# Sample states of a gated DeltaNet layer: multiplied one by one through six buffers in an unused tile, instead of all at once from sixteen

## Chip, cores, metric

One Trainium2 chip, all 8 cores of it. Each core runs the same program on its own share of the batch: one prompt sequence and 16 sample sequences. The metric is the device time in microseconds (us) of the slowest core.

## What is computed

One inference step of a two-layer decoder: a gated DeltaNet mixer, a gated convolutional feed-forward (ConvFFN), a pooling mixer, a second ConvFFN, a final norm. The prompt side has 16 meta tokens and 2048 tokens for each core; the sample side has 16 sequences of 8 tokens. The change is in the sample side of the delta rule. Each sample sequence brings an old state S0 of 8 heads x 128 x 128 (512 KB in float32), and with a chunk of 8 tokens the reference does one step for it:

```python
def step(S, blk):
    U_c, W_c, A_c, qd_c, kd_c, gt_c = blk
    v_new = U_c - jnp.einsum('bhid,bhde->bhie', W_c, S)
    o = jnp.einsum('bhid,bhde->bhie', qd_c, S) + jnp.einsum('bhij,bhje->bhie', A_c, v_new)
    S = S * gt_c[..., None, None] + jnp.einsum('bhid,bhie->bhde', kd_c, v_new)
    return S, o
```

The old state is used twice: in bfloat16 as a matmul operand (W S and qd S), and in float32 for the updated state that is written out.

## The kernel before, in words

The sequence is cut into six tiles of up to 384 columns (`TILES`); the last one, tile 5, holds 256 prompt columns and the 128 sample columns (16 sequences x 8). Activations lie transposed, with features on the partitions. All five engines run programs written out by hand, and every order is fixed when the program is built.

For each tile k the main work has three parts. "A": the output projection (O), the first ConvFFN's up-projection (44 steps, called U0 here) and down-projection (D0, 18 steps). "B": 32 mix slots, in which the pooling mixer of tile k is computed beside the input projection of tile k+2. "C": the second up-projection (U1, 44 steps) and down-projection (D1, 18 steps). Beside this main work runs the chunk work of the next tile, a list of small steps (`chunk_schedule`); `weave` deals it out over the main steps, about one after each. In the list a tile's jobs are its chunks of up to 128 columns, and each job has "A" steps (triangular inverse, ending in w0 and w1) and "B" steps. The list of tile 5 has two prompt jobs and then the sample job. It is dealt out over part C of tile 3 and parts A, B and C of tile 4. For tile 4 part B has no input projection (there is no tile 6), so only the pooling mixer stands there.

The B steps of the sample job are `B_S` (line 238). Before the change they are: c0 to c15, in which GpSimd issues one load for each sequence's old state, with a cast from float32 to bfloat16, into sixteen buffers `SS16` (line 2197; they lie in regions of the arena that the chunk work has just left, so c0 waits until the sample job's A steps are over); eight empty steps i0 to i7; u0 to u3, two heads each, in which TensorE takes a PSUM bank (ring `R_SB`, banks 4 to 7), puts in the term of `V` and `Tt` (line 1982) and adds 32 matmuls of 16 columns, one for each head and sequence (line 1986). u0 first waits for `rec16`, the count of all sixteen loads (line 1979). ScalarE and VectorE empty each bank (lines 2075 and 2142). vt to ot1 then finish the outputs, and s0.0 to s15.1 compute the updated states through six float32 buffers `SS32`: SyncE loads the old state (line 2242), GpSimd multiplies it by the decay (line 2207), TensorE and VectorE add to it (lines 2014 and 2156), SyncE stores it (line 2235). The first three of those buffers lie in `xT[0]` (line 467), the tile of activations that no tile uses after tile 3; the other three lie in the arena.

SyncE also loads all weights of this stretch from a bfloat16 copy in memory (line 743), six pieces ahead of TensorE, in one queue with the state transfers. GpSimd multiplies the two halves of the ConvFFN (line 1403), squares for the norms (line 837) and adds window sums of the pooling mixer (line 1525). A norm is 8 matmuls over the squares (line 851), a logarithm and an exponential on ScalarE (lines 857, 859), and 8 multiplications on VectorE (line 865). The pooling mixer's map is line 1640, its residual line 1590.

`Sig` and `Eng` are thin helpers: `mark` counts a semaphore up, `wait_ge` waits for a named step. The up-projection uses four PSUM banks (0 to 3) in turn; ScalarE's step of tile half i >= 3 waits for GpSimd's product i - 3.

## Time and profile before

| | us |
|---|---|
| runs shown (3) | 2574.8, 2398.94, 2396.11; median 2398.94 |
| profiled execution, its own time | 2394.06 |
| its span (first to last instruction, slowest core, core 4) | 2392.5 |
| spans of the eight cores | 2373.6 to 2392.5 |
| granted TensorE clock of the cores | 0.914 to 0.921 |

All times in the rows further down are microseconds from the start of core 4's span. Busy times overlap between engines. PE is TensorE's matmuls, PEld its weight loads, DVE VectorE, ACT ScalarE, POOL GpSimd, SPq the queue of SyncE. A bracket behind a row gives how long the engine stood idle before it and what ended that; "issue" means that the profile shows nothing that it waited for.

### The profile page before, as it was taken

To read this page: it belongs to the slowest core of one execution; us is meant where nothing else is said; L and a number is where in the kernel's file an instruction comes from. 1 tells how busy PE (TensorE), PEld (TensorE's weight loads), DVE (VectorE), ACT (ScalarE), POOL (GpSimd) and SP (SyncE) were. 2 spreads that over 40 slices of the span, in tenths; PEclk is the share of its full clock that TensorE was granted. 3 is DMA by queue.
4 is the path that set the end of the run, shared out by engine and by line. 5 is a ranking of instruction groups with operands and counts; after the bars stand their busy time and mean duration, and the time that the engine had idled before them with its cause. 6 is when DMAs were issued, how large, how long until landed. Compare 5 with 4: busy or idle time off the path is not lost.

```text
span 2392.5 us, 47901 instructions; the slowest of 8 cores (2373.6 to 2392.5 us)
## 1 busy us (share of the span) xinstructions
PE 1964.9 (82%) x15242; PEld 1265.0 (53%) x15242; DVE 1608.7 (67%) x3084; ACT 1191.9 (50%) x2198; POOL 886.6 (37%) x1044
## 2 busy tenths in 40 slices
PE   6667777687888978988879998888999658898598
PEld 4444455545655645665545665545656334565265
DVE  5456666487557697667688577687586647484784
ACT  3345467346447447557357467347556133252152
POOL 4221333254424354423354323443232735322421
PEclk9677889989899999999999999999999689899598
DMA  9972766739997847886756743524544689846143
GB/s 186 132 90 80 159 112 114 156 101 175 177 216 160 202 129 154 181 221 162 195 141 178 187 161 114 160 98 143 159 153 148 131 153 255 269 139 183 37 136 124
DMA packets 153610, 369.08 MB, mean 154 GB/s; under 512 B 29026, under 2 KB 62818, under 8 KB 152801
## 3 DMA queue, kind: packets, MB, share of 16 engines
q1 hardware_dynamic: 109688, 267.34, 35.2%
q0 software_dynamic: 43680, 98.68, 28.1%
q8 instruction: 132, 2.16, 0.4%
q14 instruction: 110, 0.90, 0.2%
HBM read 406.90 MB, written 66.64 MB: 198 GB/s over the span
## 4 chain that ended last, share of the span: by engine, by line
PE 53%; DVE 17%; issue 11%; ACT 7%; DMA 5%; POOL 3%; SPq 2%; DVEq 0%; ACTq 0%; POOLq 0%
PE pb L1302 22%; PE pb L1422 12%; DVE arena L1049 7%; PE pb L1934 3%; DMA WS<-wts 2%; PE pb L1718 2%; PE pb L1311 2%; DVE U L865 2%; PE pb L1921 2%; ACT arena L2022 2%; PE pb L965 1%; PE pb L851 1%; DMA w<-WS 1%; SPq L743 1%; DVE arena L1565 1%
## 5 line engine op out<-in xcount | busy, mean ns | idle before, releaser
L1049 DVE SCALAR_TENSOR_TENSOR arena<-pb,vecs_sb,arena 128x384 f32<-128x384 f32 (+2 forms) x1488 | 819.6, 571 | 195.7 <-ACT arena L1332 111.5
L1302 PE MATMUL pb<-U,WS 128*128 128x386 bf16 (+1 forms) x4224 | 770.7, 327 | 42.8 <-DVE arena L1049 15.1
L1302 PEld LDWEIGHTS pb<-U,WS 128*128 128x128 bf16 x4224 | 400.6, 100 | 281.5 <-issue 75.4
L1332 ACT ACTIVATE arena<-pb,vecs_sb 128x384 f32<-128x384 f32 (+1 forms) x528 | 344.6, 656 | 349.4 <-PE pb L1302 312.4
L1403 POOL TENSOR_TENSOR arena<-arena 128x384 bf16<-128x384 f32 (+1 forms) x264 | 253.2, 960 | 483.8 <-ACT arena L1353 436.3
L1422 PE MATMUL pb<-arena,WS 128*128 128x384 bf16 (+1 forms) x2112 | 360.2, 322 | 17.5 <-DVE arena L1049 7.7
L2022 ACT ACTIVATE arena<-pb 128x512 bf16<-128x512 f32 (+1 forms) x461 | 257.0, 581 | 219.4 <-PE pb L1934 148.9
L965 PE MATMUL pb<-U,WS 128*128 128x387 bf16 (+3 forms) x1536 | 276.9, 334 | 46.7 <-DVE arena L1049 23.7
L1422 PEld LDWEIGHTS pb<-arena,WS 128*128 128x128 bf16 x2112 | 204.7, 99 | 131.1 <-issue 21.9
L2115 DVE TENSOR_TENSOR arena<-pb,msk 128x512 bf16<-128x512 f32 (+1 forms) x238 | 155.4, 670 | 127.6 <-PE pb L1921 127.1
L712 POOL DMA_DIRECT2D WS<-wts x182 | 105.0, 578 | 359.2 <-PE pb L1302 102.6
L965 PEld LDWEIGHTS pb<-U,WS 128*128 128x128 bf16 x1536 | 150.5, 101 | 161.4 <-issue 82.7
L837 POOL TENSOR_TENSOR sqF<-xT 128x384 bf16<-128x384 f32 (+1 forms) x120 | 99.1, 826 | 317.4 <-DVE xT L1452 185.5
L845 ACT ACTIVATE sqF<-xT 128x384 bf16<-128x384 f32 (+1 forms) x120 | 60.7, 506 | 285.5 <-DVE xT L1452 149.1
L1452 DVE TENSOR_TENSOR xT<-pb,xT 128x384 f32<-128x384 f32 (+1 forms) x96 | 51.6, 538 | 180.7 <-PE pb L1422 180.3
L1934 PE MATMUL pb<-arena 128*128 128x128 bf16 (+1 forms) x1472 | 139.3, 228 | 32.2 <-DVE arena L2115 15.9
L1934 PEld LDWEIGHTS pb<-arena 128*128 128x128 bf16 (+1 forms) x1472 | 104.8, 101 | 75.3 <-issue 53.1
L1353 ACT ACTIVATE arena<-arena 128x384 f32<-128x384 f32 (+1 forms) x264 | 131.7, 499 | 8.5 <-DVE arena L1049 6.7
L1525 POOL TENSOR_TENSOR arena<-arena 128x398 f32<-128x398 f32 (+8 forms) x120 | 101.4, 853 | 71.3 <-DVE U L1607 29.6
L994 ACT ACTIVATE arena<-arena 128x384 bf16<-128x384 f32 (+1 forms) x144 | 72.1, 505 | 83.0 <-DVE arena L1049 66.6
L1003 ACT ACTIVATE arena<-pb,vecs_sb 128x384 f32<-128x384 f32 (+1 forms) x144 | 80.3, 558 | 43.0 <-PE pb L965 42.1
L1921 PE MATMUL pb<-arena 128*128 128x128 bf16 (+1 forms) x808 | 76.7, 225 | 29.2 <-ACT arena L2022 19.3
(210 smaller groups left out, 2407.8 us busy)
## 6 DMA issues: line engine op xcount, KB each, us to landing
WS<-w SPq DMA_DIRECT2D x264, 512.0 KB, 4.3
WS<-wts POOLq DMA_DIRECT2D x120, 512.0 KB, 8.7
WS<-w SPq DMA_DIRECT2D x130, 352.0 KB, 4.0
w<-WS SPq DMA_DIRECT2D x48, 512.0 KB, 6.7
WS<-wts POOLq DMA_DIRECT2D x62, 352.0 KB, 6.2
w<-WS SPq DMA_DIRECT2D x32, 352.0 KB, 5.9
w<-wts POOLq DMA_DIRECT2D x17, 512.0 KB, 17.0
arena<-xp SPq DMA_DIRECT2D x15, 512.0 KB, 9.5
```

The lines of the kernel that those rows point to most:

```text
L712: pool.e.dma_start(out=self.WS[:, n % NW, 0:c], in_=self.wts[W_BASE[stage] + i, :, 0:c]).then_inc(*self.S["wp%d" % (n % NW)].mark(n))
L965: i = pe.e.matmul(out, lhsT=w[:, kc, c0:c0 + 128], rhs=xn[:, kc, o:n + 3], start=(kc == 0), stop=(kc == 7))
L1049: i = dve.e.scalar_tensor_tensor(out=out[:, off:off + m], in0=pb[:, off + tap:off + tap + m], scalar=w, in1=out[:, off:off + m], op0=ALU.m ...
L1302: ins = pe.e.matmul(pb[:, 0:n + 2], lhsT=w[:, ab, kc, :], rhs=xn[:, kc, 0:n + 2], start=(kc == 0), stop=(kc == 7))
L1332: act.e.activation(out=b["t0"][s % 6][:, 0:n], in_=self.ring.of(k, sg, "up", s)[:, 2:2 + n], func=AF.Identity, bias=self.vcol(fcb, fc), sc ...
L1353: act.e.activation(out=b["sa"][i % 3][:, 0:n], in_=b["t0"][2 * i % 6][:, 0:n], func=AF.Silu).then_inc(*S["silu"].mark(k, sg, i))
L1403: pool.e.tensor_tensor(out=b["hT"][:, i, 0:n], in0=b["sa"][i % 3][:, 0:n], in1=b["t0"][(2 * i + 1) % 6][:, 0:n], op=ALU.mult).then_inc(*S[ ...
L1422: ins = pe.e.matmul(pb[:, 0:n], lhsT=w[:, j, :], rhs=b["hT"][:, i, 0:n], start=(i == 0), stop=(i == 21))
L1921: i = mm(p[0:L, sl(hh)], lhsT=v["LI"][0:L, sl(h)], rhs=idb if lev == 1 else B[0:L, sl(h)], start=True, stop=True)
L1934: i = mm(p[0:L, sl(hh)], lhsT=a[0:L, sl(h)], rhs=c[0:L, sl(h)], start=True, stop=True)
L2022: cp = lambda out, in_, sc=1.0: act.e.activation(out=out, in_=in_, func=AF.Copy, scale=sc)
L2115: tt(out=h3(out[0:L, cs], L), in0=h3(P()[0:L, 0:4 * L], L), in1=m, op=ALU.mult).then_inc(*mark(k, "A", j, "-" + name))
```

## The change

1. The sixteen buffers `SS16` become six (`NSC`), and they lie in `xT[0]` instead of the arena. Each has a semaphore of its own.
2. The steps c0 to c5 move ahead of the A steps of the sample job. c6 to c15 each wait until TensorE has used the same buffer (step U of six sequences earlier).
3. u0 to u3 no longer hold matmuls. Sixteen steps U0 to U15 take their place, one for each sequence: U0 takes the four banks and puts in the term of `V` and `Tt` of all heads; each U step then adds 8 matmuls of 16 columns (all heads of one sequence), into all four banks. They alternate with c6 to c15. u0 to u3 are only the emptying of the banks, and wait for U15.
4. The float32 buffers `SS32` change places: the first three now lie in the arena, the last three in `xT[0]`. So SyncE's first three loads wait for steps of the chunk work, and the last three for U15.
5. The eight empty steps go. The list of tile 5 has 238 steps instead of 230.

```diff
-B_S = (["c%d" % s for s in range(16)] + ["i%d" % s for s in range(8)] + ["u0", "u1", "u2", "u3", "vt", "vx", "oT0", "oT1", "ot0", "ot1"]
+NSC = 6
+B_S = ([x for s in range(16) for x in ("U%d" % s, "c%d" % (s + NSC))[:2 if s + NSC < 16 else 1]] + ["u0", "u1", "u2", "u3", "vt", "vx", "oT0", "oT1", "ot0", "ot1"]
...
+        if jobs[j][0] == "S":
+            out += [("B", j, "c%d" % s) for s in range(NSC)]
         for i, s in enumerate(a_steps(lev(j))):
...
-        b["SS16"] = [A([128, 8, 128], BF16) for _ in range(11)]
-        b["SS16"] += [A([128, 8, 128], BF16) for _ in range(5)]
-        b["SS32"] = [spare[:, i * 1024:(i + 1) * 1024].rearrange("p (h v) -> p h v", v=128) for i in range(3)]
+        b["SS16"] = [spare.bitcast(BF16)[:, i * 1024:(i + 1) * 1024].rearrange("p (h v) -> p h v", v=128) for i in range(NSC)]
-        b["SS32"] += [A([128, 8, 128], F32) for _ in range(3)]
+        b["SS32"] = [A([128, 8, 128], F32) for _ in range(3)]
+        b["SS32"] += [spare[:, i * 1024:(i + 1) * 1024].rearrange("p (h v) -> p h v", v=128) for i in range(3)]
...
+            elif name[0] == "U":
+                s = int(name[1:])
+                if s == 0:
                     pe.wait_ge(S["cact"], k, "A", j, "-w1")
                     pe.wait_ge(S["cpool"], k, j, "qd")
+                    for q in range(4):
+                        p = self.ring.take(pe, R_SB, (k, part, j, "u%d" % q), S["cdve"], k, part, j, "-u%d" % q).rearrange("p (a h i) -> p a h i", a=2, h=2)
+                        for hh in range(2):
+                            h = 2 * q + hh
+                            mm(p[:, 0, hh, :], lhsT=v["V"][:, h1(h)], rhs=v["Tt"][:, sl(h)], start=(hh == 0), stop=False, skip_group_check=True)
+                pe.wait_ge(S["rc%d" % (s % NSC)], s)
+                for h in range(8):
+                    p = self.c_bank(k, part, j, "u%d" % (h // 2)).rearrange("p (a h i) -> p a h i", a=2, h=2)
+                    i = mm(p[:, :, h % 2, 8 * s:8 * s + 8], lhsT=b["SS16"][s % NSC][:, h, :], rhs=v["WQ"][:, :, h * 128 + 8 * s:h * 128 + 8 * s + 8], start=False, stop=(s == 15), skip_group_check=True)
                 i.then_inc(*mark(k, part, j, name))
...
-                act.wait_ge(S["cpe"], k, "B", j, name)
+                act.wait_ge(S["cpe"], k, "B", j, "U15")
...
                 if s == 0:
+                    pool.wait_ge(S["tr"], NTL - 3, "Y", 2, 1)
+                if s >= NSC:
+                    pool.wait_ge(S["cpe"], k, "B", j, "U%d" % (s - NSC))
+                pool.e.dma_start(out=b["SS16"][s % NSC], in_=self.st_rec[s].rearrange("h k v -> k h v")).then_inc(*S["rc%d" % (s % NSC)].mark(s))
...
-            if part == "B" and name == "c0":
+            if part == "B" and name == "U0":
                 sp.wait_ge(S["cact"], k, "A", j, "-w1")
+                sp.wait_ge(S["cpool"], k, j, "qd")
+                sp.wait_ge(S["cpool"], k, j, "Xs")
+                sp.wait_ge(S["cdve"], k, "B", j - 1, "-S1")
...
-                sp.wait_ge(S["cpe"], k, "B", j, "u3")
+                sp.wait_ge(S["cpe"], k, "B", j, "U15")
```

The order of GpSimd's instructions around the sample job, before. L1525 are window sums in the mix slots, L837 squares for the norm ahead of U1, L876 the left edge of its input, L1403 products of U1:

```order
L837 TENSOR_TENSOR sqF<-xT 128x384
L1525 TENSOR_TENSOR arena<-arena 128x398 x2
L2197 DMA arena<-st_rec 128x8x128
L837 TENSOR_TENSOR sqF<-xT 128x384
L2197 DMA arena<-st_rec 128x8x128 x3
L1489 COPY HP<-arena 128x120
L837 TENSOR_TENSOR sqF<-xT 128x384
L2197 DMA arena<-st_rec 128x8x128 x2
L837 TENSOR_TENSOR sqF<-xT 128x384
L2197 DMA arena<-st_rec 128x8x128 x2
L876 COPY U<-XHF 128x8x2
L2197 DMA arena<-st_rec 128x8x128 x8
```

And now, where lines have moved by one (L2198 is L2197 of before): first in D0, where c0 to c5 stand, L1404 being the last products of U0 and L838 squares:

```order
L1404 TENSOR_TENSOR arena<-arena 128x384 x3
L2198 DMA xT<-st_rec 128x8x128 x2
L1404 TENSOR_TENSOR arena<-arena 128x384
L2198 DMA xT<-st_rec 128x8x128 x2
L838 TENSOR_TENSOR sqF<-xT 128x384
L2198 DMA xT<-st_rec 128x8x128 x2
L838 TENSOR_TENSOR sqF<-xT 128x384 x2
```

and then in the mix slots:

```order
L1526 TENSOR_TENSOR arena<-arena 128x398 x2
L838 TENSOR_TENSOR sqF<-xT 128x384
L2198 DMA xT<-st_rec 128x8x128 x2
L1490 COPY HP<-arena 128x120
L838 TENSOR_TENSOR sqF<-xT 128x384
L2198 DMA xT<-st_rec 128x8x128
L838 TENSOR_TENSOR sqF<-xT 128x384
L2198 DMA xT<-st_rec 128x8x128
L877 COPY U<-XHF 128x8x2
L2198 DMA xT<-st_rec 128x8x128 x6
L1404 TENSOR_TENSOR arena<-arena 128x384 x6
```

Eight loads stood ahead of the edge copy and eight behind it; now four stand ahead of it (c6 to c9) and six behind (c10 to c15).

TensorE before, from the last maps of the pooling mixer (L1640) over the norm (L851) into U1 (L1302, 8 matmuls a step):

```order
L1640 MATMUL pb<-U,arena 128x384 x12
L851 MATMUL pb<-sqF,ones_m 128x384 x8
L1302 MATMUL pb<-U,WS 128x386 x64
L1982 MATMUL pb<-arena 128x128 x2
L1986 MATMUL pb<-arena 128x2x8 x32
L1302 MATMUL pb<-U,WS 128x386 x8
```

And now (L1983 and L1987 are the two lines of the sample states, L1641, L852 and L1303 the others):

```order
L1983 MATMUL pb<-arena 128x128 x8
L1987 MATMUL pb<-arena,xT 128x2x8 x8
L1641 MATMUL pb<-U,arena 128x384 x2
...
L1641 MATMUL pb<-U,arena 128x384 x4
L1987 MATMUL pb<-arena,xT 128x2x8 x24
L852 MATMUL pb<-sqF,ones_m 128x384 x8
L1987 MATMUL pb<-arena,xT 128x2x8 x24
L1303 MATMUL pb<-U,WS 128x386 x16
L1987 MATMUL pb<-arena,xT 128x2x8 x8
L1303 MATMUL pb<-U,WS 128x386 x16
```

Six sequences (U0 to U5) now stand between the maps and ahead of the norm, three (U6 to U8) between the norm and U1's first step, U9 after two steps of U1, U10 after four and U11 to U15 after one more each.

## Rows read from the trace of the kernel before

**Rows 1.** Waits, 1885 to 1965 us: engine, line, waited for, total, times, longest.
```profile
POOL arena L2197 <- issue: 30.3, 1, 30.3
...
PE pb L1982 <- DMA arena<-st_rec: 23.5, 1, 23.5
ACT arena L1332 <- POOL arena L1403: 22.9, 2, 22.0
```
**Rows 2.** Timeline of TensorE: start, busy, line, count, idle before.
```profile
1906.39 14.26 PE L1302 MATMUL pb<-U,WS 128*128 128x386 bf16 x64 [2.07 <-DVE U L865]
...
1944.13 0.37 PE L1982 MATMUL pb<-arena 128*128 128x128 bf16 x2 [23.49 <-DMA arena<-st_rec]
1944.30 1.05 PE L1986 MATMUL pb<-arena 128*128 128x16 bf16 x32
1945.20 2.73 PE L1302 MATMUL pb<-U,WS 128*128 128x386 bf16 x8
...
1955.02 0.61 PE L1992 MATMUL pb<-idb,arena 128*128 128x128 bf16 x8
```
**Rows 3.** Windows: stretch, length, busy and count of five engines, PEclk, DMA share, GB/s.
```profile
1891.00:1906.00 15.00, 5.43 (x15) 1.80 (x15) 7.44 (x10) 2.58 (x5) 14.98 (x20) 0.50 1.01 195
1921.00:1944.00 23.00, 0.00 (x0) 0.00 (x0) 1.10 (x2) 1.65 (x3) 3.30 (x4) 0.60 1.12 156
1830.00:1865.00 35.00, 33.42 (x266) 22.02 (x263) 16.52 (x24) 8.68 (x16) 10.31 (x9) 1.00 0.55 173
1985.00:2065.00 80.00, 69.93 (x453) 38.02 (x452) 46.63 (x81) 22.05 (x39) 37.53 (x29) 0.98 1.02 280
```
**Rows 4.** Line L2197: its first, second, last two of fifteen, and sixteenth load.
```profile
L2197 POOL DMA_DIRECT2D arena<-st_rec x1: 967/967/967, 1893.3 to 1893.3; - x1
DMA to landing us min/median/max: 9.9/9.9/9.9
...
L2197 POOL DMA_DIRECT2D arena<-st_rec x1: 947/947/947, 1895.0 to 1895.0; - x1
DMA to landing us min/median/max: 13.1/13.1/13.1
...
L2197 POOL DMA_DIRECT2D arena<-st_rec x2: 942/946/950, 1907.6 to 1908.5; - x2
DMA to landing us min/median/max: 28.4/29.6/30.7
...
L2197 POOL DMA_DIRECT2D arena<-st_rec x1: 881/881/881, 1939.8 to 1939.8; - x1
DMA to landing us min/median/max: 4.2/4.2/4.2
```
**Rows 5.** DMA issues, 1890.5 to 1939.5 us: transfers, count, KB each, median us to landing.
```profile
arena<-st_rec POOLq DMA_DIRECT2D x15, 256.0 KB, 19.9
WS<-w SPq DMA_DIRECT2D x5, 512.0 KB, 11.2
```
**Rows 6.** Timeline, end of the mix slots.
```profile
1889.57 1.07 ACT L2022 ACTIVATE arena<-pb 128x512 bf16<-128x512 f32 x2
...
1895.45 3.02 DVE L1590 SCALAR_TENSOR_TENSOR xT<-pb,vecs_sb,xT 128x384 f32<-128x384 f32 x5
...
1900.59 0.87 POOL L837 TENSOR_TENSOR sqF<-xT 128x384 bf16<-128x384 f32 x1
...
1901.60 2.72 PE L851 MATMUL pb<-sqF,ones_m 128*128 128x384 bf16 x8 [3.86 <-POOL sqF L837]
...
1905.62 4.32 DVE L865 SCALAR_TENSOR_TENSOR U<-xT,vecs_sb,rsF 128x384 bf16<-128x384 f32 x8 [7.15 <-ACT rsF L859]
```
**Rows 7.** Timeline of GpSimd in D0.
```profile
1835.44 1.00 POOL L1403 TENSOR_TENSOR arena<-arena 128x384 bf16<-128x384 f32 x1 [3.39 <-DVE arena L1049]
1838.52 0.83 POOL L837 TENSOR_TENSOR sqF<-xT 128x384 bf16<-128x384 f32 x1 [2.08 <-DVE xT L1452]
```
**Rows 8.** Waits, 1985 to 2065 us.
```profile
PE pb L1422 <- DMA WS<-w: 6.2, 4, 3.2
```

23 lines of the change are left out of this document (2 added, 21 removed).

## The prediction

> **What bounds the kernel now.** I first listed the waits around the place where the sixteen state loads stand, then the timeline there, then a table of stretches. The waits show two long ones at once [rows 1]: TensorE stands 23.5 us for a load of an old state, and GpSimd stands 30.3 us ahead of one of its own load instructions, which in turn holds ScalarE for 22.9 us in two pieces, because the ConvFFN's products are behind it on GpSimd. The timeline places it [rows 2]: TensorE starts U1 at 1906.39, does 64 matmuls (8 steps) in 14.26 us, and then does nothing until 1944.13. In the stretch 1921 to 1944 no engine has more than 3.3 us of work while the transfer engines are full, share 1.12 [rows 3]. So for 23 us this kernel is a transfer of 16 states, and nothing else.
>
> The loads themselves say why [rows 4]. The first is issued at 1893.3 and lands 9.9 us later; the second takes 13.1 us, the fifteenth, issued at 1908.5, 30.7 us, so it is in at 1939.2. The sixteenth is not issued before 1939.8, half a microsecond after that, and then lands in 4.2 us, at 1944.0. All sixteen gate u0. From 1891.3 to 1939.2 there are 24 transfers [rows 5]: 15 loads, 5 pieces of weights, and SyncE's three float32 states and one output by the code. That is 47.9 / 24 = 2.0 us each. This is the rate I use below for the queue as a whole.
>
> **The change, part by part.** The sum is made against the profiled execution's own time, 2394.06 us, a span of 2392.5. Up to 1891 I take nothing to change by more than 1 us.
>
> *c0 to c5 in D0.* Six issues at 0.95 us [rows 4] are 5.7 us on GpSimd. There it stands idle 3.39 us ahead of the last product and 2.08 ahead of the first squares [rows 7], for want of VectorE; two issues (1.9) fit into the first gap, two into the second, two into the next. What hides them is that idle time; without it, 5.7 us. The transfers share with the weights in a stretch with DMA share 0.55 [rows 3], so 16 us of room in 35, and are needed only 50 us later. I take 0, bounds 0 and +3.
>
> *U0 to U5 in the mix slots.* U0 waits for ScalarE's copy of w1, whose row ends at 1889.57 + 1.07 = 1890.6 [rows 6]. Behind U0 in TensorE's queue is the next map, and VectorE uses that map's bank only at 1895.45 [rows 6], since it waits for window sums. So the wait costs 0. TensorE has 5.43 us of work in the 15 us to 1906 [rows 3]; the six groups (a quarter of 1.05 us each [rows 2]) find room. What would be late if not: the norm.
>
> *Fewer issues ahead of the norm.* The norm's matmuls start at 1901.60, after GpSimd's last squares at 1900.59 [rows 6]. Six issues stood ahead of those squares since 1893.3; now three do. The bound behind them is VectorE's residual, whose row of five ends at 1898.5 and whose fourth, the one squared, at about 1897.9. So the squares can run from about 1898, 2.6 us sooner, the norm ends near 1901.8, and VectorE's last step before U1 starts at 1903.1 instead of 1905.62. Taken alone: -2.5, and U1 would start at 1903.9.
>
> *U6 to U8 ahead of U1: a new wait.* These need c6, c7, c8, which are the first three in the queue behind SyncE's four transfers, just as c0 to c2 were. c6 goes out at about 1894.2 and by the first row's 9.9 us lands at 1904.1; c7 goes out at 1895.1 like the old second load and lands at 1908.2; c8, at the rate of 2.0, lands about 1909.8. TensorE is then through U8 at 1910, and behind it waits all of U1. So U1 starts at 1910 instead of 1906.4: +3.6 against before (the 2.5 above are spent in it). Bounds: -2.5, if c8 is in before 1904, and +8, if the three together land 4.4 us later than this.
>
> The Trainium skill, "DMA: Bandwidth & Descriptors", section "Anatomy of one DMA", gives a load about 2.0 us plus its bytes at 436 GB/s, an estimate of 3.2 us for 512 KB. By it the loads would be in before TensorE asks, and the sum would be 6 us lower. The rows of this case, 9.9 and 13.1 us in the queue and 4.2 alone, disagree, and they go before.
>
> *U9 to U15 between the steps of U1.* From 1910 on, two steps with the clock low (2.6 us each by the row of 2.73 us for 8), then 1.33 each, and 0.25 for each U. U15 would be due at 1926.5. Its load is bounded by the transfers. From 1891 there are now 10 loads of the cast kind (c6 to c15), 4 of SyncE and 5 of weights, 19 at 2.0 us = 38 us: all in at about 1929. So the last U steps wait 2 to 3 us together, and U15 and its step are through at 1929.5.
>
> *The stall and what follows it.* Before, the step of U1 behind u0 ended at 1947.7, and three more steps with u1, u2, u3 between them ended at 1955.0 [rows 2]. Now the same three steps hold no U work: 3 x 1.33 = 4.0, so 1933.5. The difference is 1955.0 - 1933.5 = 21.5 us. As parts: the idle 23.5 goes; the four groups of u (4 x 1.05) are mostly in idle time now, about -2; two steps at the low clock are not repeated, -1.5; new waits ahead of U8, +3.6, and at U14 and U15, +3; the rest is rounding of about 1.
>
> *c15's issue.* GpSimd waited 30.3 us with it [rows 1]. I read this as the price of fifteen loads outstanding; now there are at most six. If instead it always waits until the load before it is in, it goes out at about 1926 and lands at 1930: TensorE +1 to +3, and GpSimd's products are late by little, as TensorE can run four banks ahead.
>
> *The float32 buffers.* Copies and loads are the same in number and size. The first three go out when w1 is copied, as before; the last three 20 us sooner, and are first used ten steps later. 0.
>
> *The denser list.* The state updates start at step 19 of U1 instead of 17 and end at the same place in D1. From 1985 to 2065 the transfers are full (share 1.02) and TensorE is busy 70 of 80 us [rows 3], of which 6.2 us are waits for weights behind them [rows 8]. With two steps less room, 2 x 1.5 us, between 0 and +3 can come back. I take +1, near the low end, since TensorE is busy for 70 of the 80 us.
>
> Sum: 21.5 - 1 = 20.5 us gained, and 2394.06 - 20.5 = 2373.6 for that execution. The undisturbed runs shown are 2396.11 and 2398.94, so it lies 2 to 5 us below them; for the median, 2398.94 - 20.5 is 2378.4. I forecast between the two values, **2376 us**. Bounds of the parts together: best -2.5 - 3.6 - 3 on top, so about 30 us gained; worst +3 (D0), +4.4 (U8 at its upper bound), +4 (U15), +3 (the late stretch), so about 8 us gained.
>
> **Rivals.**
>
> *A. The queue keeps most of it.* Each load now waits for a buffer, so the queue is never deep, and weights take their turn in between. If a load costs 3 us and not 2.0 while U1 runs (15 to 30 us to landing in the worst rows speak for it, the 4.2 us alone against), ten loads are through at 1891 + 8 + 5 x 2 + 30 = 1939. U15 is then 9 to 10 us later than in my sum, and the gain is 11 us: 2387 us.
>
> *B. It is given back.* The transfers in part C of tile 4 are the same bytes; only six loads have left it. If the stretch from 1985 on is bound by them from end to end, the state updates end when the queue is through and not when TensorE is. For it: share 1.02. Against it: TensorE waits only 6.2 us for weights there, and it is busy for 70 of the 80 us. The six loads moved (12 us at 2.0) are gained in any case, less 3 for the denser list: about 9 us, 2390 us.
> The Trainium skill, "DMA: Bandwidth & Descriptors", section "Issuing engines are not separate DMA queues", says that transfers from all queues run on the same 16 engines and interleave, so issuing elsewhere or in another order buys no bandwidth. By that rule, the trace agrees: 23 us without work beside a full share; only the shift into D0 would count.
>
> *C. Slower.* In U1 every step of TensorE stands behind a U step. If c6 to c15 each come late by the full price of a load that is not queued ahead, 4.2 us to landing plus 0.95 to issue plus the wake-up of GpSimd, the chain U(s), issue, landing, U(s+6) turns into a ring of six; ten loads then cost 10 x 5.2 = 52 us if only one is under way at a time. That decides from the point at which GpSimd reaches c6 only after TensorE stands at U6. The kernel would end about 52 - 23.5 - 2 = 26 us later, 2422 us. Against it: GpSimd is at c6 at 1894 and TensorE is busy with maps until 1897.
>
> *D. Nothing.* If the 23.5 us lie beside another wait of the same length (the products on GpSimd, 30.3 us for its issue), and c15's issue is as late as before, at 1939, TensorE stops a few steps on instead: 2394. Since GpSimd's wait is by the rows for the same loads, I hold this unlikely.
>
> **How the numbers follow.** My forecast 0.62, A 0.18, B 0.12, C 0.03, D 0.05. All but C's far end lie within 2% (48 us) of before, which is about what a measurement of this kernel tells from no change. Faster by over 2% would need twice the whole idle time: 0.02. Slower by over 2% would need rival C at twice its price: 0.01. Within 2%: 0.97. The range takes the forecast's bounds and reaches to B: 2365 to 2391.
>
> **What would show it.** In the profile of after: no idle of TensorE over 6 us at the sample lines; a wait of 2 to 5 us ahead of U1's first step for a state load (if none, my price for c7 and c8 is wrong); c0 to c5 landing in D0 without TensorE waiting for weights there; no issue gap of tens of us on GpSimd; U15 about 24 us after U1's start before, near 1929; part D1 of tile 4 ending about 20 us sooner, with waits for weights of 6 to 9 us in it. If U15 comes at 1938, A holds. If U15 is early and D1 ends only 9 us sooner, B holds.

## The result, and the profile after the change

The changed kernel takes 2381.18 us (median of five runs, 2373.12 to 2417.75) beside 2398.3 us for the kernel before on the same chip (2395.62 to 2574.8). The ratio is 0.9925, with a 95% interval from 0.9901 to 0.9949, so about 18 us are gained (12 to 24). Ratios here use undisturbed executions only; in some others the cores of one die run at a lower granted clock and the time is up to 8% longer, whatever the kernel. The profiled execution takes 2373.12 us, with a span of 2371.6 us (slowest core, core 3), 20.9 us less than the profiled one before. 2376 us was forecast, from a gain of 20.5, with a range of 2365 to 2391. All lines of the new kernel are one higher than before in this place (L2198 for L2197, L1303 for L1302, L1987 for L1986).

The waits around the sample loads, from 1885 to 1965 us, beside [rows 1]:

```profile
POOL xT L2198 <- PE pb L1987: 10.5, 3, 6.3
PE pb L1987 <- DMA xT<-st_rec: 10.4, 3, 5.3
...
POOL xT L2198 <- issue: 4.6, 2, 3.9
```

TensorE's wait of 23.5 us for a load has become 10.4 us in three pieces, and GpSimd's 30.3 us ahead of a load are gone. Where the three pieces lie is seen in TensorE's timeline (start, busy time, line, idle before), beside [rows 2]:

```profile
1867.28 0.33 PE L852 MATMUL pb<-sqF,ones_m 128*128 128x384 bf16 x1
...
1881.44 1.01 PE L1935 MATMUL pb<-arena 128*128 128x128 bf16 x8 [7.49 <-POOL arena L2187]
...
1893.64 0.40 PE L1987 MATMUL pb<-arena,xT 128*128 128x16 bf16 x8
...
1900.59 2.72 PE L852 MATMUL pb<-sqF,ones_m 128*128 128x384 bf16 x8 [2.47 <-POOL sqF L838]
1908.62 0.36 PE L1987 MATMUL pb<-arena,xT 128*128 128x16 bf16 x8 [5.32 <-DMA xT<-st_rec]
1913.02 0.36 PE L1987 MATMUL pb<-arena,xT 128*128 128x16 bf16 x8 [4.04 <-DMA xT<-st_rec]
1914.45 0.36 PE L1987 MATMUL pb<-arena,xT 128*128 128x16 bf16 x8 [1.06 <-DMA xT<-st_rec]
1914.78 4.17 PE L1303 MATMUL pb<-U,WS 128*128 128x386 bf16 x16
...
1929.27 0.35 PE L1987 MATMUL pb<-arena,xT 128*128 128x16 bf16 x8
1929.47 7.00 PE L1303 MATMUL pb<-U,WS 128*128 128x386 bf16 x40
1936.33 0.61 PE L1993 MATMUL pb<-idb,arena 128*128 128x128 bf16 x8
```

On this core all the waiting is ahead of U1, at U6, U7 and U8 (1908.62, 1913.02, 1914.45). U1 starts at 1914.78. From then on TensorE is not held by a load here, and U15 comes at 1929.27. On five of the other cores it is: they wait 0.7 to 5.8 us ahead of U14 and U15, which is 1.9 us in the mean of all eight, beside a mean of 8.1 us ahead of U1. The longest is on core 2:

```profile
1923.58 0.36 PE L1987 MATMUL pb<-arena,xT 128*128 128x16 bf16 x8 [5.30 <-DMA xT<-st_rec]
```

There is also a wait that I had not looked for: at 1881.44 a step of the sample job's A part stands 7.5 us for GpSimd's line L2187, the multiplication with the mask. GpSimd's timeline of the same stretch says why, first before and then after:

```profile
1869.02 2.12 POOL L2186 TENSOR_TENSOR arena<-arena,msk 128x1024 bf16<-128x1024 bf16 x1 [4.95 <-ACT arena L2022]
...
1871.90 18.73 POOL L1525 TENSOR_TENSOR arena<-arena 128x398 f32<-128x398 f32 x18 [0.21 <-POOL arena L1482]
```

```profile
1870.00 9.23 POOL L1526 TENSOR_TENSOR arena<-arena 128x398 f32<-128x398 f32 x8 [3.48 <-DVE arena L1566]
1879.19 2.11 POOL L2187 TENSOR_TENSOR arena<-arena,msk 128x1024 bf16<-128x1024 bf16 x1
1881.26 10.08 POOL L1526 TENSOR_TENSOR arena<-arena 128x398 f32<-128x398 f32 x10
...
1895.10 0.94 POOL L2198 DMA_DIRECT2D xT<-st_rec  x1
1896.77 0.87 POOL L2198 DMA_DIRECT2D xT<-st_rec  x1 [0.73 <-issue]
...
1901.46 1.75 POOL L2198 DMA_DIRECT2D xT<-st_rec  x2
1909.53 0.87 POOL L2198 DMA_DIRECT2D xT<-st_rec  x1 [6.33 <-PE pb L1987]
1913.93 0.87 POOL L2198 DMA_DIRECT2D xT<-st_rec  x1 [3.53 <-PE pb L1987]
...
1920.22 0.87 POOL L2198 DMA_DIRECT2D xT<-st_rec  x1 [3.87 <-issue]
```

The mask used to come ahead of the window sums. Now eight of them, 9.23 us, are ahead of it. The six steps c0 to c5 at the head of the sample job push its A steps one mix slot back, and one slot was enough to fall behind that block.

The transfers, by stretches of the new kernel (length, busy and count of five engines, PEclk, DMA share, GB/s), beside [rows 3], and the queues from 1893 to 1930 us (all packets and how many of them are under a size; then for each queue packets, MB, share of the 16 engines):

```profile
1832.00:1867.00 35.00, 34.29 (x253) 21.65 (x252) 14.52 (x21) 7.94 (x16) 14.95 (x15) 1.00 1.09 239
...
1915.00:1930.00 15.00, 15.00 (x132) 9.07 (x131) 9.17 (x16) 8.19 (x13) 4.51 (x5) 0.91 1.27 208
...
1965.00:2045.00 80.00, 69.85 (x447) 37.74 (x447) 45.55 (x79) 21.79 (x37) 38.21 (x28) 0.96 1.02 288
```

```profile
DMA packets 15199, 7.10 MB, mean 192 GB/s; under 512 B 10528, under 2 KB 14624, under 8 KB 15196
...
q0 software_dynamic: 10400, 2.62, 78.1%
q1 hardware_dynamic: 4796, 4.44, 41.8%
```

The early loads take the share in D0 from 0.55 to 1.09, and TensorE is busy 34.3 of 35 us there, with no wait for weights on any core: they are free. In the 15 us from 1915 TensorE works all the time beside a share of 1.27. q0 is the ten loads of GpSimd: 10,400 packets, and 0.781 x 37 us / 10 = 2.9 us of all 16 engines for each. q1 is SyncE's. Late in the tile, from 1965 to 2045, TensorE's waits for weights are about those of [rows 8]:

```profile
PE pb L1423 <- DMA WS<-w: 5.8, 3, 3.0
```

**How kernels are compared below.** The eight cores drift apart by more than 10 us before the stretch of the change is reached, so the spans of one execution say little about 5 us. In every profiled execution I therefore took, on each core, the start of TensorE's last single norm matmul in D0 of tile 4 (1867.28 above) as zero, and the mean over the eight cores of what follows: the last matmuls of L1935, a product of the sample job's A part shortly ahead of w1 ("w"), the norm of 8 matmuls ("norm"), U1's start, the step vt, and the start of TensorE's last group of matmuls, the last thing that it does ("end", with its range over the cores).

This zero is not quite the same place in the work for all kernels, because the chunk steps dealt out ahead of it differ: from the first matmul of D0 to the zero TensorE takes 36.8 us in the kernel before, 35.8 in the changed one, but 39.2 in e4 and e9. The list of tile 5 begins to be dealt out with part C of tile 3, so a second column counts the end from the first matmul of U1 there ("full"), some 247 us ahead of the zero. "full" is the fairer measure of a whole kernel; the zero serves for places near it.

```
kernel                  w    norm    U1     vt     end   (range)           full    ratio to before (95%)
before                15.4   33.0   37.8   86.6   507.9  504.8 to 512.3   755.2
changed               22.5   33.3   44.8   69.7   490.2  486.4 to 492.3   737.7   0.9925 (0.9901 to 0.9949)
e1_sp_late            22.5   33.3   38.3   65.8   488.3  479.4 to 499.2   736.0   0.9910 (0.9879 to 0.9941)
e2_mask_back          14.7   34.2   42.8   62.7   483.3  480.4 to 488.0   731.9   0.9901 (0.9874 to 0.9929)
e3_early_only         35.2   39.3   43.7   89.9   508.5  507.2 to 510.4   754.0   0.9996 (0.9977 to 1.0015)
e4_banks_only         10.7   38.8   45.1   71.8   491.7  485.8 to 502.9   742.7   0.9958 (0.9937 to 0.9979)
e5_early_old_places   15.4   33.0   37.8   73.1   494.2  488.6 to 501.0   741.9   0.9948 (0.9929 to 0.9967)
e8_both_moves         14.7   30.5   36.6   58.5   478.8  474.5 to 484.0   726.7   0.9876 (0.9858 to 0.9893)
e9_denser_only        10.7   38.0   42.8   79.9   500.7  492.6 to 507.4   751.7   0.9973 (0.9956 to 0.9990)
e10_bytes_eighth      22.5   31.9   37.4   59.3   479.7  475.5 to 485.0   727.3   0.9869 (0.9850 to 0.9889)
```

The change gains 507.9 - 490.2 = 17.7 us from the zero and 755.2 - 737.7 = 17.5 in full, as the timed runs say. Each row is one execution. How far one can be off is seen in e12 below, whose full time is 4.6 us above that of the kernel before (759.8) while its timed runs are the same (ratio 1.0003). Differences of under 5 us at the end are therefore no more than indications; those at w, at the norm and at U1 agree on all cores far better where no load is waited for.

### The profile page after: what moved, and what is told of

Read it like the earlier page. It is cut to its first block, busy times and chain, and to the rows that moved or that the text cites. A ratio compares the mean times of both kernels' runs of the same rounds, so it can differ in the third digit from the quotient of the medians.

```text
span 2371.6 us, 47921 instructions; the slowest of 8 cores (2362.5 to 2371.6 us)
## 1 busy us (share of the span) xinstructions
PE 1959.6 (83%) x15242; PEld 1261.6 (53%) x15242; DVE 1603.8 (68%) x3084; ACT 1190.8 (50%) x2198; POOL 886.5 (37%) x1044
## 4 chain that ended last, share of the span: by engine, by line
PE 54%; DVE 18%; issue 10%; ACT 7%; DMA 6%; POOL 3%; SPq 2%; DVEq 0%; ACTq 0%; POOLq 0%
PE pb L1303 22%; PE pb L1423 12%; DVE arena L1050 7%; PE pb L1935 3%; DMA WS<-wts 2%; PE pb L1719 2%; PE pb L1312 2%; DVE U L866 2%; PE pb L1922 2%; PE pb L966 2%; ACT arena L2023 2%; PE pb L852 1%; DMA w<-WS 1%; SPq L744 1%; DVE arena L1566 1%
## 5 line engine op out<-in xcount | busy, mean ns | idle before, releaser
L1303 PE MATMUL pb<-U,WS 128*128 128x386 bf16 (+1 forms) x4224 | 768.6, 326 | 44.1 <-DVE arena L1050 15.4
L1303 PEld LDWEIGHTS pb<-U,WS 128*128 128x128 bf16 x4224 | 399.5, 99 | 280.3 <-issue 75.6
L1404 POOL TENSOR_TENSOR arena<-arena 128x384 bf16<-128x384 f32 (+1 forms) x264 | 253.0, 959 | 493.2 <-ACT arena L1354 441.5
L838 POOL TENSOR_TENSOR sqF<-xT 128x384 bf16<-128x384 f32 (+1 forms) x120 | 99.3, 828 | 310.6 <-DVE xT L1453 176.3
L1935 PE MATMUL pb<-arena 128*128 128x128 bf16 (+1 forms) x1472 | 140.5, 229 | 35.8 <-DVE arena L2116 15.2
L1935 PEld LDWEIGHTS pb<-arena 128*128 128x128 bf16 (+1 forms) x1472 | 105.2, 101 | 79.5 <-issue 57.6
```

The costliest lines, as they stand in the source:

```text
L1303: ins = pe.e.matmul(pb[:, 0:n + 2], lhsT=w[:, ab, kc, :], rhs=xn[:, kc, 0:n + 2], start=(kc == 0), stop=(kc == 7))
L1404: pool.e.tensor_tensor(out=b["hT"][:, i, 0:n], in0=b["sa"][i % 3][:, 0:n], in1=b["t0"][(2 * i + 1) % 6][:, 0:n], op=ALU.mult).then_inc(*S[ ...
L1935: i = mm(p[0:L, sl(hh)], lhsT=a[0:L, sl(h)], rhs=c[0:L, sl(h)], start=True, stop=True)
```

## The experiments

The first four split the change in two and try the two things seen in the profile. The other eight follow from what they gave.

### e1: SyncE's four transfers later

```diff
-            if part == "B" and name == "U0":
+            if part == "B" and name == "u0":
                 sp.wait_ge(S["cact"], k, "A", j, "-w1")
```

> The changed kernel with one block moved: SyncE's output of the state (o_prec) and its first three float32 state loads go out at step u0, behind U15, and no longer at U0. Same work, same bytes. Places: on its slowest core the changed kernel had its last norm matmul of tile 4's D0 at 1867.28 us, U1's first step at 1914.78 (47.5 later), 2373.12 us in all. Theory (c6 to c8 stand in a queue behind SyncE's four transfers): at 2.0 us a transfer they land up to 8 us sooner, the bound behind them is then the norm, whose VectorE steps run to about 1909, so U1 starts 41 to 43 us after that last norm matmul, waits of TensorE for state loads ahead of U1 fall from 10.4 us to under 5, and the kernel ends 4 to 6 us sooner than the changed one, ratio to before about 0.990. Rival 1 (a load takes 12 to 15 us here whatever else is in the queue): waits of 10 us stay, no gain, 0.9925. Rival 2 (the float32 states are late at s0.0): GpSimd waits for them there, and the kernel is 0 to 5 us slower than the changed one.

U1 starts at 38.3 instead of 44.8, even a little sooner than forecast, and vt comes 3.9 us sooner. The end is 1.9 us sooner in the mean, with a wide range, and the ratio, 0.991, can't be told from the changed kernel's. So the theory holds for the place that it speaks of: c6 to c8 do queue behind these four transfers. Rival 1 is out. Most of what is not kept comes back behind U1's start: on four cores TensorE waits 5.6 to 7.4 us for loads there, mostly ahead of U15, and has vt at 69.2 to 70.5; on the other four there is no such wait, and vt is at 61.7 to 63.2. Rival 2 is out for seven cores, where GpSimd waits at most 1.9 us for a float32 state (0.4 to 2.4 in the changed kernel); on one, core 5, it waits 5.5.

### e2: the mask back in its place

c0 to c5 lose their steps; GpSimd issues them beside six steps that stood in D0 before.

```diff
-        if jobs[j][0] == "S":
-            out += [("B", j, "c%d" % s) for s in range(NSC)]
...
+            at = [("B", last - 1, "S0"), ("B", last - 1, "S1"), ("B", last - 1, "o0"), ("B", last - 1, "o1"), ("A", last, "g0"), ("A", last, "g1")]
+            if self.jobs[k][last][0] == "S" and (part, j, name) in at:
+                s = at.index((part, j, name))
...
+                pool.e.dma_start(out=b["SS16"][s], in_=self.st_rec[s].rearrange("h k v -> k h v")).then_inc(*S["rc%d" % s].mark(s))
```

> The changed kernel, but c0 to c5 have no steps of their own in the list: each is issued beside a step that stood in that stretch before the change, so every step from A's first to w1 is back at its old place (and the list has six steps less). Theory: in the changed kernel the mask of GpSimd slid behind a block of eight window sums (1869 to 1881 us), TensorE waited 7.5 us for it, w1 came about 3.6 us late and c6 was issued at 1896.9 where I had 1894.2. Here the mask is ahead of that block, the wait of 7.5 us is gone, c6 is issued 2 to 3 us sooner, U1 starts 2 to 3 us sooner after the last norm matmul of D0 (44 to 45 us instead of 47.5 on the slowest core), and the kernel ends 2 to 3 us sooner: ratio about 0.9915. Rival (the rate of the transfers sets c8's landing, not c6's issue): U1 starts at the same place, within 1 us, no gain.

TensorE's timeline (core 5, whose last norm matmul of D0 starts at 1870.89; the products of L1935 are L1933 here, the sample matmuls L1985):

```profile
1876.76 1.01 PE L1933 MATMUL pb<-arena 128*128 128x128 bf16 x8 [1.75 <-DVE arena L2114]
...
1905.97 0.36 PE L1985 MATMUL pb<-arena,xT 128*128 128x16 bf16 x8 [6.75 <-DMA xT<-st_rec]
...
1912.81 0.36 PE L1985 MATMUL pb<-arena,xT 128*128 128x16 bf16 x8 [2.93 <-DMA xT<-st_rec]
1915.40 0.36 PE L1985 MATMUL pb<-arena,xT 128*128 128x16 bf16 x8 [2.23 <-DMA xT<-st_rec]
```

The wait of 7.5 us is gone, c6 is issued 24.0 us after the zero instead of 27.8, and U1 starts 2.0 us sooner, as forecast. But the end comes 6.9 us sooner, 5.8 in full, about twice what I had said; the timed ratios of the two kernels can't be told apart. Of the 6.9, 4.3 us are there at the first norm of D1 (134.0 against 138.3), and the rest comes behind it. The list is six steps shorter here, so U15 stands behind seven steps of U1 and not behind nine, TensorE's waits for loads behind U1's start fall from 1.9 us to 0.5 in the mean, and the state updates have more room. The mask's place and the shorter list are not taken apart by any run. The rival is out: c6's issue did matter.

### e3 and e5: the early loads alone

e3 is the kernel before with c0 to c5 at the head of the sample job, in six buffers of the x tile, and ten buffers in the arena for the rest. The groups u0 to u3 and their 32 matmuls stay. The float32 buffers lie as in the changed kernel.

```diff
-B_S = (["c%d" % s for s in range(16)] + ["i%d" % s for s in range(8)] + ["u0", "u1", "u2", "u3", "vt", "vx", "oT0", "oT1", "ot0", "ot1"]
+B_S = (["c%d" % s for s in range(NSC, 16)] + ["i%d" % s for s in range(8)] + ["u0", "u1", "u2", "u3", "vt", "vx", "oT0", "oT1", "ot0", "ot1"]
...
+        if jobs[j][0] == "S":
+            out += [("B", j, "c%d" % s) for s in range(NSC)]
...
```

> The kernel before with one half of the change: c0 to c5 go out in D0, into six buffers in the unused x tile; c6 to c15 keep buffers of their own (ten) and all sixteen still gate u0, whose four groups of 32 small matmuls stay as they were. Theory (19 transfers of 2.0 us from 1891 on instead of 25, and no stall of GpSimd with ten loads outstanding): all are in at about 1929 to 1931, TensorE waits 8 to 11 us ahead of u0 instead of 23.5, GpSimd's issue wait of 30.3 us is gone, and the kernel ends 12 to 14 us sooner than before, ratio about 0.9945; the splitting by sample is then worth the other 4 to 7 us. Rival 1 (the split is worth nothing): ratio 0.9925 as the changed kernel. Rival 2 (GpSimd's issue of the last load always waits for the load before it): an issue wait of 15 to 20 us ahead of c15, and a gain of 10 us or less.

Nothing was gained: 0.9996. Here is what happened to the ten loads (GpSimd, core 2, zero at 1864.10), and to TensorE ahead of u0:

```profile
1903.38 0.94 POOL L2203 DMA_DIRECT2D arena<-st_rec  x1
...
1940.93 0.88 POOL L2203 DMA_DIRECT2D arena<-st_rec  x1 [28.68 <-issue]
```

```profile
1945.49 0.37 PE L1986 MATMUL pb<-arena 128*128 128x128 bf16 x2 [22.16 <-DMA arena<-st_rec]
```

c6 goes out 39.3 us after the zero, where c0 went out at 24.8 before. With a list of 230 steps the six new ones push the A steps back by more than in the changed kernel, w from 15.4 to 35.2. Six loads fewer in the queue, and the queue starts 14.5 us later. The one has eaten the other. My theory and rival 1 both missed, on something that the experiment had in it without my seeing it. And c15 still waited 28.7 us, with nine loads ahead of it and not fourteen; rival 2 had such a wait in it, if a shorter one, but not the reason why the gain is missing. e5 repeats it with the A steps in their old places (the loads issued as in e2, six empty steps behind c15):

```diff
-B_S = (["c%d" % s for s in range(NSC, 16)] + ["i%d" % s for s in range(8)] + ["u0", "u1", "u2", "u3", "vt", "vx", "oT0", "oT1", "ot0", "ot1"]
+B_S = (["c%d" % s for s in range(NSC, 16)] + ["i%d" % s for s in range(8 + NSC)] + ["u0", "u1", "u2", "u3", "vt", "vx", "oT0", "oT1", "ot0", "ot1"]
```

> As e3_early_only, but c0 to c5 have no steps of their own, and six empty steps behind c15 keep the list at its old length, so that every step from A's first to w1 stands where it stood before. In e3_early_only c6 went out 14.7 us later after the last norm matmul of D0 than c0 did before (33 to 39 us after it against 24.8), because the steps of A had slid behind GpSimd's window sums; that ate the gain. Places after that norm matmul in the kernel before, mean of eight cores: U1 37.8 us, vt 86.6, TensorE's last instruction 507.9. Theory (the loads are one queue of about 2.9 us of all 16 engines each, beside SyncE's nine transfers of 1.8; ten loads instead of sixteen are about 17 us less of it, in a time shared 1.3-fold about 14): TensorE's wait ahead of u0 falls from 23 to 9 to 12 us, vt comes at 72 to 75, the end at 493 to 496, ratio to before about 0.994. Rival (early loads are worth nothing, the result of e3_early_only stands as it is): 1.000.

Now w, norm and U1 stand where they stood before, vt comes at 73.1 and the end at 494.2: 13.7 us gained (13.3 in full), ratio 0.9948, as the theory said. TensorE's wait ahead of u0 is 9.3 us in the mean of the cores, 5.1 to 13.8; the longest is on core 1:

```profile
1937.19 0.37 PE L1984 MATMUL pb<-arena 128*128 128x128 bf16 x2 [13.81 <-DMA arena<-st_rec]
```

### e4 and e9: the banks alone, and the list alone

e4 has the six buffers in a ring and U0 to U15, but c0 to c5 stand behind w1.

```diff
-B_S = ([x for s in range(16) for x in ("U%d" % s, "c%d" % (s + NSC))[:2 if s + NSC < 16 else 1]] + ["u0", "u1", "u2", "u3", "vt", "vx", "oT0", "oT1", "ot0", "ot1"]
+B_S = (["c%d" % s for s in range(NSC)] + [x for s in range(16) for x in ("U%d" % s, "c%d" % (s + NSC))[:2 if s + NSC < 16 else 1]] + ["u0", "u1", "u2", "u3", "vt", "vx", "oT0", "oT1", "ot0", "ot1"]
...
-        if jobs[j][0] == "S":
-            out += [("B", j, "c%d" % s) for s in range(NSC)]
...
```

> The changed kernel with the other half: the steps U0 to U15 with six buffers in a ring, but c0 to c5 are issued after w1 where c0 stood before, so all sixteen loads fall behind 1893. Theory (transfers set the end: 25 at 2.0 us from 1891 on): U15 at about 1941 to 1944, the steps of U1 done meanwhile are about as many as before, the four groups are hidden, and the kernel ends 4 to 9 us sooner than before, ratio 0.996 to 0.998. Rival 1 (a ring of six loads at 15 us to landing each gives 2.5 us a load or more): U15 at 1950 or later, no gain or up to 10 us slower than before, 1.000 to 1.004. Rival 2 (the early loads are worth nothing): 0.9925.

The end is at 491.7, 16.2 us sooner than before, but only 12.5 sooner in full, and the timed ratio, 0.9958, says 10 us. With 238 steps in the list and none of them ahead of A, w comes at 10.7 and c0 goes out 17.7 us after the zero, where before has 24.8. Of these 7 us, 3.7 are the zero itself, which stands later in this kernel (251.0 us behind the start of U1 of tile 3, before 247.3); counted from there the queue of loads starts 3.4 us sooner. I had not counted that. TensorE's last wait for a load ends at 65.6 us after the zero (core 1, the latest: 1929.08 - 1863.48), which is 1934 on the timeline of before if the zeros are laid on each other and 1938 in full, where I had 1941 to 1944. This kernel had a third edit in it, the density of the list. e9 makes that edit alone, in the kernel before:

```diff
-B_S = (["c%d" % s for s in range(16)] + ["i%d" % s for s in range(8)] + ["u0", "u1", "u2", "u3", "vt", "vx", "oT0", "oT1", "ot0", "ot1"]
+B_S = (["c%d" % s for s in range(16)] + ["i%d" % s for s in range(16)] + ["u0", "u1", "u2", "u3", "vt", "vx", "oT0", "oT1", "ot0", "ot1"]
```

> The kernel before with eight more empty steps ahead of u0, nothing else: its list has 238 steps then, as the changed kernel's, and A's steps come earlier (e4_banks_only, with a list of 238 and no early loads, had A's last products 10.7 us after the last norm matmul of D0 where before has 15.4, and its first load about 7 us sooner). Theory (what counts is when the queue of sixteen loads starts): c0 goes out some 5 to 7 us sooner after D0's last norm matmul than the 24.8 of before, all are in 5 to 7 us sooner, and the kernel ends 4 to 7 us sooner, ratio 0.9975. Then part of what e4_banks_only gained (16.2 us between the norm matmul and the end) is the list and not the banks. Rival (the loads ahead of U1 hold up the norm, or the state updates are pressed together later): 1.000.

```profile
1889.13 0.97 POOL L2197 DMA_DIRECT2D arena<-st_rec  x1
...
1941.90 0.88 POOL L2197 DMA_DIRECT2D arena<-st_rec  x1 [29.84 <-issue]
```

(GpSimd, core 7, zero at 1871.44.) c0 goes out at 17.7, and the end is 7.2 us sooner by the zero, which stands 3.7 us later here too. In full, c0 goes out 3.4 us sooner and eight empty steps gain 3.6 us; the timed runs say 6.5, with an interval from 2.4 to 10.5 (0.9973). So the list helps, by some 4 to 7 us. The range over the cores is wide, 492.6 to 507.4. The banks by themselves are then 500.7 - 491.7 = 9.0 us, and as much in full. That is of the size of what they remove, c15 landing alone, 4.8 us after c14 (1939.2 to 1944.0), and four groups of 1.05 us. But the timed ratios of e4 and e9 differ by 3.6 us only and their intervals overlap, so the 9.0 are not firm.

### e10: an eighth of the bytes

```diff
-                pool.e.dma_start(out=b["SS16"][s % NSC], in_=self.st_rec[s].rearrange("h k v -> k h v")).then_inc(*S["rc%d" % (s % NSC)].mark(s))
+                nh = 8 if s < NSC else 1
+                pool.e.dma_start(out=b["SS16"][s % NSC][:, 0:nh], in_=self.st_rec[s, 0:nh].rearrange("h k v -> k h v")).then_inc(*S["rc%d" % (s % NSC)].mark(s))
```

> The changed kernel, but c6 to c15 load one head of eight (32 KB as stored instead of 256); so seven eighths of ten states are left out. Same issues, same waits, same order. Theory V (the volume of the transfers, 2.9 us of all engines each, makes TensorE's waits at U6 to U8 and holds U15): those waits fall from 10.4 us to under 3, U1 starts 37 to 39 us after D0's last norm matmul instead of 44.8, vt at 61 to 63 instead of 69.7, and the end comes 6 to 8 us sooner, ratio about 0.990. Rival L (latency: issue, landing and wake-up cost 8 to 12 us whatever the size): waits of 8 us or more stay, ratio 0.9925.

Queue q0 from 1890 to 1927 us, and TensorE's waits for loads, core 3:

```profile
q0 software_dynamic: 1440, 0.33, 10.1%
```

```profile
1900.88 0.54 PE L1987 MATMUL pb<-arena,xT 128*128 128x16 bf16 x16 [2.59 <-DMA xT<-st_rec]
1903.66 0.36 PE L1987 MATMUL pb<-arena,xT 128*128 128x16 bf16 x8 [2.24 <-DMA xT<-st_rec]
```

Both are beside waits of 10.4 us in the changed kernel. U1 starts at 37.4, where it started before the change, and the end is 10.5 us sooner than the changed kernel's: theory V, and by more than I had said. The waits that are left, 4.8 us on core 3 and 3 in the mean, are not under its 3. The edit also shortens the issues themselves, from some 0.9 us to 0.5 or 0.6, and the norm is 1.4 us sooner by it. So in the changed kernel the volume of ten loads, with its issues, still costs 10 us.

### e8: both moves together

e2 with SyncE's block at u0, as in e1.

> The changed kernel with both moves: c0 to c5 issued beside old steps (as e2_mask_back) and SyncE's output and first three float32 loads behind U15 (as e1_sp_late). Places after the last norm matmul of D0, mean of eight cores: the changed kernel has U1 at 44.8, vt at 69.7, TensorE's end at 490.2; e1_sp_late 38.3, 65.8, 488.3; e2_mask_back 42.8, 62.7, 483.3. Theory (two causes of one delay, SyncE's four transfers ahead of c6 to c8, and c6 issued late): U1 at 36 to 38, vt at 57 to 60, end at 479 to 482, 9 to 11 us sooner than the changed kernel, ratio 0.988. Rival (once c6 goes out sooner the norm on VectorE sets U1's start, and SyncE's loads come back as a wait at s0.0): no more than e2_mask_back, end at 483 or later, 0.990.

TensorE's timeline, core 5, zero at 1867.19:

```profile
1897.71 2.72 PE L850 MATMUL pb<-sqF,ones_m 128*128 128x384 bf16 x8 [1.35 <-POOL sqF L836]
1903.14 0.36 PE L1985 MATMUL pb<-arena,xT 128*128 128x16 bf16 x8 [2.41 <-DMA xT<-st_rec]
1904.59 0.36 PE L1985 MATMUL pb<-arena,xT 128*128 128x16 bf16 x8 [1.09 <-DMA xT<-st_rec]
1915.99 0.34 PE L1985 MATMUL pb<-arena,xT 128*128 128x16 bf16 x8 [0.29 <-DMA xT<-st_rec]
1919.90 0.34 PE L1985 MATMUL pb<-arena,xT 128*128 128x16 bf16 x8 [2.19 <-DMA xT<-st_rec]
1926.96 0.61 PE L1991 MATMUL pb<-idb,arena 128*128 128x128 bf16 x8
```

The theory holds: U1 at 36.6, vt at 58.5, the end at 478.8 (a little under the forecast), ratio 0.9876 (0.9858 to 0.9893). That is 29 us less than before and 11 less than the changed kernel, whose interval lies wholly above this one. It is about what e10 gets by leaving the bytes out, with all of them moved. It is the fastest complete kernel of this study, 2364.41 us at the median. Between e2 and e8 lies only SyncE's block, 4.5 us at the end (5.2 in full), while U1 starts 6.2 us sooner. The timed ratios of e2 and e8 overlap, so this last number is an indication.

### e6, e7, e11, e12: why GpSimd waited 30 us ahead of c15

e3 had shown that fourteen loads outstanding are not needed for it. Four edits of the kernel before looked for what is. In e6 and e7 TensorE's wait ahead of u0 is changed to match, which the diffs below don't show.

The last load with a semaphore of its own (e6), eight loads of two states (e7), the buffers of c0 and c15 exchanged (e11), and a wait that is long over ahead of c6 to c15 (e12):

```diff
-                pool.e.dma_start(out=b["SS16"][s], in_=self.st_rec[s].rearrange("h k v -> k h v")).then_inc(*S["rec16"].mark(s))
+                pool.e.dma_start(out=b["SS16"][s], in_=self.st_rec[s].rearrange("h k v -> k h v")).then_inc(*S["rec16" if s < 15 else "recl"].mark(s))
```

```diff
+                if s % 2 == 0:
+                    pool.e.dma_start(out=b["pairs"][s // 2], in_=self.st_rec[s:s + 2].rearrange("s h k v -> k (s h) v")).then_inc(*S["rec16"].mark(s // 2))
```

```diff
+        b["SS16"][0], b["SS16"][15] = b["SS16"][15], b["SS16"][0]
```

```diff
+                if s >= 6:
+                    pool.e.wait_ge(S["cact"].sem, S["cact"].at((k, "A", j, "-w1")))
```

> The kernel before; only c15 signals a semaphore of its own, instead of the one that all sixteen share. Theory S (GpSimd's 30 us ahead of c15 belong to the shared semaphore: the sixteenth load would bring it to 256 while others are under way; the changed kernel, with six semaphores, has no such wait of its own at c15): the wait is gone, c15 goes out 0.9 us after c14, the products are not held up, and c15 lands with the others, so u0 starts 1 to 3 us sooner and the kernel ends 1 to 4 us sooner, ratio 0.9985 to 0.9995. Rival Q (it belongs to the place in GpSimd's transfer queue, which is the same in both kernels, or to the number outstanding): the wait of about 30 us stays as it was, ratio 1.000.

> The kernel before, with its sixteen state loads issued as eight, of two states and 512 KB each, onto the same semaphore. Bytes and packets are the same. Theory S (the shared semaphore at 256): eight loads bring it to 128, so GpSimd waits nowhere; all in at about 1941 on that timeline, u0 2 us sooner; ratio 0.998 to 1.000. Rival Q (the place in the queue, counted in packets): GpSimd waits ahead of the eighth issue, until the seventh has landed, and then 512 KB go alone, some 7 us: u0 3 to 5 us later than before, ratio 1.001 to 1.002. Rival N (the number of instructions outstanding): no wait, like S. Also: an issue of 2,080 packets takes 0.9 us if the price is by instruction, 1.8 if by packets.

> The kernel before; c0 and c15 have exchanged their buffers. GpSimd waited 27 to 33 us ahead of the last load in every kernel with more than six loads outstanding (before, e3, e5, e6, e7), whatever its semaphore and its size, and not in those with the ring of six in the x tile (after, e1, e2, e4, e8). Theory B (it is tied to the place that c15 is written to): the wait moves to c0 or goes. Rival (it is not): 30 us ahead of c15 as before; ratio 1.000.

> The kernel before; c6 to c15 each carry a wait on a semaphore value that was reached long ago (w1), as the loads of the ring of six carry one. Theory W (the wait of 30 us goes with loads issued one behind another without a wait between them, or with the place in GpSimd's stream of instructions, which these ten move): it goes, or stands ahead of another instruction. Rival (it goes with loads that are outstanding, nine or more at the last one): 30 us ahead of c15 as before. Ratio 0.998 to 1.000 either way.

The row of the last load in each, in this order (the first fence is e6, then e7 with its line's durations, e11 and e12):

```profile
1942.32 0.88 POOL L2198 DMA_DIRECT2D arena<-st_rec  x1 [31.51 <-issue]
```

```profile
L2200 POOL DMA_DIRECT2D arena<-st_rec x8: 1141/1184/1232, 1895.8 to 1939.7; - x8
...
1939.71 1.15 POOL L2200 DMA_DIRECT2D arena<-st_rec  x1 [32.71 <-issue]
```

```profile
1948.73 0.88 POOL L2198 DMA_DIRECT2D arena<-st_rec  x1 [35.01 <-issue]
```

```profile
1947.32 0.88 POOL L2199 DMA_DIRECT2D arena<-st_rec  x1 [32.58 <-issue]
```

The wait stood ahead of the last load in all four, and the times are those of before: 1.0007 (0.9988 to 1.0025) for e6, 1.0003 (0.9990 to 1.0015) for e7, 1.0003 (0.9986 to 1.0020) for e12; there is no ratio for e11. So it is not the semaphore, not the buffer's place, not a run of loads without waits between them. It isn't the number outstanding alone either: in the kernel before c14 goes out at once at 1908.5, when two of the fourteen ahead of it are in [rows 4], and in e3 and e5 c15 is held behind nine. What ends the wait is plain: in all eight kernels that have it, on all their 64 cores, c15 (or the last pair) goes out 0.5 to 0.6 us after the load before it has landed. What starts it is not. What is left is the place in GpSimd's queue of transfers together with loads under way. In the kernels with a ring of six, where at most six are, c15 is held for up to 6.8 us, but by U9: with loads of full size it goes out 1.1 us after U9 on every core whose trace has all sixteen U steps, 0.5 us more than its neighbours take behind their U, and mostly long before c14 has landed (in the changed kernel by 4.9 us or more). The cause stays open. Its price before was at most the 4.8 us by which c15 lands behind c14: e5 has the wait too (13.9 to 27.0 us) and gains all that its six loads promise.

## Why the prediction came out as it did

The forecast gain was 20.5 us, measured are 18 in the timed runs and 17.5 to 17.7 in the stretch itself. The median, 2381.18, lies 5 us above the 2376 and inside the range. The sign and the mechanism were right, but several steps of the sum were not, and that the total came near is in part luck: U1's start was priced 3.4 us too early, and the way from there to U15 some 2 us too long.

**Nothing changes by more than 1 us up to 1891.** This is the step that failed. The mask's move, which the sum had at nothing, lies ahead of that point. I had counted the steps of the list only in its late part, as two steps less room for the state updates. The six new ones at its head moved every A step of the sample job one slot back, the mask behind eight window sums, and w from 15.4 to 22.5. c6 went out 27.8 us after the zero; my 1894.2 is 25.7. e2, which takes this back and shortens the list by six, gains 5.8 to 6.9 us. The order of GpSimd's instructions, laid beside the old one, would have shown the mask's move before any run.

**Fewer issues ahead of the norm, -2.5.** Did not come: the norm is at 33.3, before it was at 33.0. The mask's 2.1 us stand among the window sums now, and shift the squares. With the mask in its place and SyncE's transfers out of the way (e8) the norm is at 30.5, the 2.5 us sooner that I had taken.

**U6 to U8 ahead of U1, +3.6.** The mechanism was right, and its size was off. U1 starts 44.8 - 37.8 = 7.0 us later. My upper bound was +8; the cores lie between +5.4 and +9.7. e1 names the larger part, SyncE's four transfers (U1 6.5 us sooner without them), e2 the other (2.0).

**U9 to U15 wait 2 to 3 us together, U15 through at 1929.5.** Right within 1 to 2 us, and for a mixture of reasons. In the mean of the cores U15 starts 62.0 us after the zero; on the timeline of before that is 1930.6. The waits are 1.9 us in the mean, but 0 on three cores and 5.8 on one. On core 3 there is none: the last load is in at 1920.2 + 8.1 = 1928.3, and U15 follows at 1929.27 when TensorE gets to it. So the transfers set this point on five cores, as I said, and TensorE's own work sets it on three. The late start of U1 is made good in part, because the work from U1's start to U15 takes some 15.4 us without the waits (14.5 on core 3) and not 16.5, and the remaining loads land meanwhile.

**The stall of 23.5 us and c15.** The stall is gone. At the twelfth step of U1 the changed kernel is some 20 us ahead, where the sum had 21.5. In full, the parts are e5 (early loads, 13.3) and e9 against e4 (banks, 9.0), together 22.3; e2, which has both and the A steps nearly where they were, gains 23.3, and less the 5.8 between it and the changed kernel that is the 17.5 of the change. The early loads are firm (their timed ratio says 12.4); the 9.0 and the 5.8 are not, by their timed ratios, so that the parts add up so well says little. My reading of GpSimd's 30.3 us as the price of fifteen loads outstanding was wrong.

**c0 to c5 in D0 cost nothing.** Right. D0 has no wait for weights, and from its first matmul to the zero it takes 35.8 us, before it was 36.8. **The float32 buffers cost nothing.** Nearly right: GpSimd waits 0.4 to 2.4 us for one of the first three, before it was at most 0.7. The first three and the output are what c6 waits behind; they did so in the sum, too, but I didn't ask whether they had to.

**The denser list costs 1 us late.** The lead over before is 19.0 us at the first norm of D1 (157.3 to 138.3) and 17.7 at the end, so some 1.3 us are given back there, and 2 to 3 from the twelfth step of U1 on, at the upper end of the bounds. In the stretch from 1965 on TensorE waits 5.8 us for weights, before it was 6.2 [rows 8].

**The rivals.** A needed 3 us a load and U15 at 1938: a load does take 2.9 us of all engines, but they serve SyncE's queue beside it (share 1.27), and U15 is at 1929. B needed the lead to be lost from 1985 on: all but 1 to 3 us of it is kept. Nor was the shift into D0 all that could count, as B has it: the same transfers in another order (e8) end 11 us sooner still. C needed one load at a time: six are under way until c11. D is out: no second wait of that length has come up. The worst case of the bounds was added up wrong: the four terms take 13 to 14 us from the 20.5, which leaves 6 or 7 us of gain and not 8.

**The price of a load.** 2.0 us for each of 24 transfers was a mean over unlike things, and served only because the mixture stayed alike. By packets the rows make more sense. The ten loads have 1,040 packets each and take 0.781 x 37 x 16 / 10400 = 44 ns for a packet on one engine, and at an eighth of the loads' size (e10) 0.101 x 37 x 16 / 1440 = 42 ns. The 4,796 packets of q1 are SyncE's three float32 states and its output, 1,040 each if they are cut alike, and some 636 for five pieces of weights; the window's row of packet sizes speaks for it, as 14624 - 10528 = 4,096 packets of the window are between 512 bytes and 2 KB, four times 1,024. If the first four cost 44 ns a packet too, 0.418 x 37 x 16 = 247 us of single engines leave 64 for the weights, 100 ns for each packet of 4 KB. By this estimate eight times the bytes cost little over twice the time, and four transfers of SyncE were three quarters of its engine time. That fits with what moving them was worth.

The Trainium skill, "DMA: Bandwidth & Descriptors", section "Why small descriptors are slow (HBM only)", says that each packet has a fixed overhead beside its bytes, which weighs on small pieces; a head's row of a state is 512 bytes in memory here and 256 in bfloat16. The estimate of the lines above agrees in direction and not in size: with the page's 3 cycles beside one for each 32 bytes, a packet of 4 KB would take 131 / 19 = 6.9 times as long as one of 512 bytes, also an estimate, and the lines give 2.3 times. The fit that the Trainium skill has in "DMA: Bandwidth & Descriptors", section "Anatomy of one DMA", an estimate of 3.2 us for a 512 KB load, does not hold in a queue: landing took 8.1 to 26.2 us in the changed kernel.

## What to carry to other kernels

Where code is dealt out by position over other work, steps that are added at the head of a list move everything behind them: compare the order on every engine first, and look for what slid behind a long block. That, with six steps more in the list, cost about 6 us here, and it hid in an experiment a whole gain of 13. When transfers are the bound, ask when the queue starts and what stands ahead of the piece that is needed first; moving four transfers that nobody waited for yet, and six issues, gained another 11 us. When an experiment takes a change apart, count the list's length as a part of its own. And when places are compared from a common instruction, check that the same work lies ahead of it: here a zero that had slid by 3.7 us made 3.6 us look like 7.2.

## What was not expected of the hardware

GpSimd was held 14 to 38 us ahead of its last state load in eight kernels, whatever the semaphore, the buffer, the size or the waits in between, and until 0.5 to 0.6 us after the load before it had landed (e3: c14 issued at 1911.3, landed 29.0 us later, c15 issued at 1940.93). In the six kernels with a ring of six it was not. An issue of 2,080 packets took 1.18 us, one of 1,040 0.91 and one of 144 (e10) 0.53 to 0.60, so more than half of the price of a state's issue is by instruction.
